# Value products of the attention as three rounded products, with scores and projections issued between them

**Profile.** How to read it: one execution, slowest core, us unless ns; L and a number is a source line. 1 busy time by engine, 2 the same in 40 slices (tenths; PEclk the granted TensorE clock), 3 DMA queues, 4 the chain that set the end, 5 groups by cost and what they waited for, 6 DMA issues and landing times.

```text
span 2192.3 us, 26368 instructions
## 1 busy us (share of the span) xinstructions
PE 2110.8 (96%) x10319; PEld 1373.3 (63%) x10319; DVE 875.9 (40%) x1246; ACT 564.0 (26%) x998; POOL 4.7 (0%) x8
## 2 busy tenths in 40 slices
PE   7999999999999999999999899998999989998986
PEld 5787888888887777888888545353534444444432
DVE  4762667666676665346333301112020302021114
ACT  4263432222246664113222511010101110011102
POOL 0000000000000000000000000000000000000000
PEclk9999999999999999999999999999999999999999
DMA  9948675887760001533422799999999999999998
GB/s 364 385 162 297 231 259 200 318 305 280 281 231 25 25 1 57 178 131 128 164 87 87 309 392 408 426 426 428 427 427 427 428 428 427 427 428 427 426 422 308
DMA packets 144063, 634.81 MB, mean 290 GB/s; under 512 B 11986, under 2 KB 29544, under 8 KB 112756
## 3 DMA queue, kind: packets, MB, share of 16 engines
q1 hardware_dynamic: 139348, 625.38, 72.5%
q10 hardware_dynamic: 4640, 8.40, 1.0%
HBM read 621.15 MB, written 12.58 MB: 289 GB/s over the span
## 4 chain that ended last, share of the span: by engine, by line
PE 84%; DMA 12%; DVE 2%; ACT 1%; issue 0%; SPq 0%; DVEq 0%; ACTq 0%
PE bank L804 24%; PE bank L1311 23%; PE bank L806 13%; DMA e_wide<-in_w_e_up 10%; PE bank L1283 5%; PE bank L990 5%; PE bank L864 3%; PE bank L1083 3%; PE bank L1303 1%; PE bank L1071 1%; DMA e_slot<-in_w_e_down 1%; PE bank L1304 1%; PE bank L769 1%; PE bank L1293 1%; PE bank L1195 1%
## 5 line engine op out<-in xcount | busy, mean ns | idle before, releaser
L1311 PE MATMUL bank<-e_wide,xgT 128*64 128x512 f32 x1456 | 404.5, 606 | 42.7 <-DMA e_wide<-in_w_e_up 26.4
L1492 ACT ACTIVATE w_hi<-stage 128x1024 fp32r<-128x1024 f32 (+1 forms) x168 | 175.4, 1044 | 594.5 <-PE bank L804 339.8
L1918 DVE TENSOR_TENSOR w_lo<-stage,w_hi 128x1024 fp32r<-128x1024 f32 (+1 forms) x168 | 202.4, 1205 | 302.6 <-ACT w_hi L1492 302.0
L1311 PEld LDWEIGHTS bank<-e_wide,xgT 128*64 128x64 f32 x1456 | 130.8, 139 | 285.1 <-issue 284.2
L1311 PE MATMUL bank<-e_slot,xgT 128*64 128x512 f32 x584 | 207.0, 598 | 0.0
L1311 PE MATMUL bank<-e_wide,heT 128*64 128x512 f32 x672 | 167.4, 594 | 0.0
L804 PE MATMUL bank<-hT_hi,w_hi 128*128 128x512 f32 x512 | 159.1, 392 | 0.0
L804 PE MATMUL bank<-hT_lo,w_hi 128*128 128x512 f32 x512 | 157.9, 390 | 0.0
L804 PE MATMUL bank<-hT_hi,w_lo 128*128 128x512 f32 x512 | 157.7, 389 | 0.0
L2490 DVE TENSOR_TENSOR x<-x,bank 128x512 f32<-128x512 f32 x128 | 79.6, 682 | 191.8 <-PE bank L1304 190.3
L1993 DVE SCALAR_TENSOR_TENSOR ada_acc<-ada_tile,siluc,ada_acc 128x1024 f32<-128x1024 f32 x116 | 148.8, 1282 | 6.7 <-DMA ada_tile<-in_w_ada 1.0
(11 more groups left out here) (363 smaller groups left out, 2961.4 us busy)
## 6 DMA issues: line engine op xcount, KB each, us to landing
e_wide<-in_w_e_up SPq DMA_DIRECT2D x49, 2048.0 KB, 17.3
e_wide<-in_w_e_gate SPq DMA_DIRECT2D x42, 2048.0 KB, 15.1
e_wide<-in_w_e_down SPq DMA_DIRECT2D x42, 2048.0 KB, 17.2
ada_tile<-in_w_ada SPq DMA_DIRECT2D x156, 512.0 KB, 5.8
stage<-in_w_in SPq DMA_DIRECT2D x96, 512.0 KB, 6.6
e_slot<-in_w_e_gate SPq DMA_DIRECT2D x43, 1024.0 KB, 16.4
e_slot<-in_w_e_down SPq DMA_DIRECT2D x41, 1024.0 KB, 17.1
e_slot<-in_w_e_up SPq DMA_DIRECT2D x30, 1024.0 KB, 10.8
```

The lines of the kernel that those rows point to most:

```text
L1311: last = mm(acc[h][64 * e:64 * e + 64, :], stationary(e), weights(h, e), start=first, stop=end)
L1492: A(w_hi[:, c % NSPLIT, :, 0:width], stage[:, c % NSTAGE, :, 0:width], ACT.Copy).then_inc(hi_ready, 1)
L1918: V.tensor_tensor(w_lo[:, c % NSPLIT, :, 0:width], stage[:, c % NSTAGE, :, 0:width], w_hi[:, c % NSPLIT, :, 0:width].bitcast(F32), ALU.sub ...
```

**Old kernel.**

| what | before |
| --- | --- |
| median time of three executions | 2192.13 us |
| lowest and highest | 2192.0, 2192.78 us |
| span of the profiled execution | 2192.3 us |
| TensorE busy (matmul) | 2110.8 us, 96%, 10319 instructions |
| VectorE busy | 875.9 us, 40%, 1246 instructions |
| ScalarE busy | 564.0 us, 26%, 998 instructions |
| granted TensorE clock in 40 slices | 9 tenths or more in each |
| DMA traffic in the slices of the experts (from the 24th on) | 392 to 428 GB/s, but for the last with 308 |
| DMA traffic in the slices of the attention (13th to 16th) | 25, 25, 1, 57 GB/s |
| chain that ended last, by engine | PE 84%, DMA 12%, DVE 2%, ACT 1% |

**Computes.**

```python
def _mla_attention(qn, qr, kn, kr, v):
    def block(args):
        qn_b, qr_b = args
        s = (jnp.einsum('bhqd,bhkd->bhqk', qn_b, kn) + jnp.einsum('bhqr,bkr->bhqk', qr_b, kr)) * scale
        p = jax.nn.softmax(s, axis=-1).astype(v.dtype)
        return jnp.einsum('bhqk,bhkd->bhqd', p, v)
...
def _gqa_attention(q, k, v):
    def block(q_b):
        s = jnp.einsum('bngqd,bnkd->bngqk', q_b, k) * scale
        p = jax.nn.softmax(s, axis=-1).astype(v.dtype)
        return jnp.einsum('bngqk,bnkd->bngqd', p, v)
...
def _layer(...):
    h = _rmsnorm(x, g_mix) * (1 + sc1) + sh1
    z = h @ w_in                       # latents, GQA q/k/v, gates
    o_a, o_b = ...                     # the two attentions
    merged = sigmoid(gate_a) * (o_a @ w_br_a) + sigmoid(gate_b) * (o_b @ w_br_b)
    x = x + gt1 * (merged @ w_out)
    return x + gt2 * expert_choice_ffn(...)   # 16 experts
```

**Change tried.**

- The value products become three fp32r products each (hi x hi, lo x hi, hi x lo). ScalarE writes `pT_hi` from PSUM (`probs_hi`), VectorE `pT_lo` by a subtraction (`probs_lo`), where VectorE alone copied `pT` before. The values are kept in two parts too: `v_hi` and `v_lo` for every two MLA heads, `vg_hi` and `vg_lo` once for the GQA heads.
- The order on TensorE changes: the next GQA head's first two blocks of scores go between the value products of the current GQA head, the next step's first projection between those of the MLA head; the transposes of the next GQA queries go ahead of the unrotated scores; in the even steps after the first the key products go before the query products. ScalarE and VectorE are reordered to match, and the normalisation is done in two halves.
- The new buffers lie in the weight ring, so four of the first eight weight chunks of the branch projections are loaded after the last value product instead of before the attention.

```diff
-        v_sb = at("A", 74 * KB, "v_sb", [P, T, 2, DH])
-        pT = at("A", 70 * KB, "pT", [P, 2, S])
+        v_hi, v_lo = at("A", 74 * KB, "v_hi", [P, T, 2, DH], F32R), at("ring", 28 * KB, "v_lo", [P, T, 2, DH], F32R)
+        vg_hi, vg_lo = at("ring", 16 * KB, "vg_hi", [P, T, KVG * DH], F32R), at("ring", 20 * KB, "vg_lo", [P, T, KVG * DH], F32R)
+        pT_hi, pT_lo = at("A", 70 * KB, "pT_hi", [P, 2, S], F32R), at("ring", 24 * KB, "pT_lo", [P, 2, S], F32R)
         qg_hi, qg_lo = at("A", 14 * KB, "qg_hi", [P, S], F32R), at("A", 46 * KB, "qg_lo", [P, S], F32R)
         kn_hi, kn_lo = at("A", 30 * KB, "kn_hi", [P, S], F32R), at("A", 62 * KB, "kn_lo", [P, S], F32R)
...
+
+        def keys_first(i):
+            return 1 if i and i % 2 == 0 else 0
 
...
-                else:
+                elif c8 + AHEAD < 12:
                     load_branches(c8 + AHEAD - 8, c8 + AHEAD - 7)
                 load_ada_at(11, c8)
-            load_branches(AHEAD, 8)
...
+            sp.wait_ge(pv_done, 4 * (HM + HG))
+            load_branches(4, 8)
             sp.wait_ge(o_lo, HM + HG)
...
-            def project(i):
+            def queries(i):
+
+                pe.wait_ge(hw_lo, split_of(i, "uq"))
+                split_product(query_bank(i), by_k(4, lambda k: three(uq_hi[:, k, :], uq_lo[:, k, :], cqT_hi[:, k, :], cqT_lo[:, k, :])),
+                              True, True).then_inc(proj_done, 1)
+
+            def project_first(i):
 
                 pe.wait_ge(pro_ready, QUERY[i] + 1)
                 if i % 2 == 0:
                     pe.wait_ge(hw_lo, split_of(i, "uqr"))
                     split_product(bank[5][:, :], by_k(4, lambda k: three(uqr_hi[:, k, :, :], uqr_lo[:, k, :, :], cqT_hi[:, k, :], cqT_lo[:, k, :])),
                                   True, True).then_inc(proj_done, 1)
-                    if i:
-                        pe.wait_ge(o_lo, 2 * i)
-                pe.wait_ge(hw_lo, split_of(i, "uq"))
-                split_product(query_bank(i), by_k(4, lambda k: three(uq_hi[:, k, :], uq_lo[:, k, :], cqT_hi[:, k, :], cqT_lo[:, k, :])),
-                              True, True).then_inc(proj_done, 1)
+                else:
+                    queries(i)
+
+            def project(i):
+
+                if i == 0:
+                    queries(i)
                 pe.wait_ge(hw_lo, split_of(i, "uk"))
                 if i:
                     pe.wait_ge(pT_ready, 8 * i)
@@ -1018,6 +1032,9 @@
                     pe.wait_ge(ada_col_ready, ADA_BLOCKS - 1)
                 split_product(bank[7][:, :], by_k(2, lambda k: three(uk_hi[:, i % 2, k, :], uk_lo[:, i % 2, k, :],
                                                                      ckvT_hi[:, k, :], ckvT_lo[:, k, :])), True, True).then_inc(proj_done, 1)
+                if keys_first(i):
+                    pe.wait_ge(o_lo, 2 * i)
+                    queries(i)
 
             def values_two(i):
 
...
                 elif kt == 1:
                     pe.wait_ge(proj_lo, rests(a // 2 + 1))
                 if kt == 0:
@@ -1073,24 +1090,43 @@
                 last.then_inc(pT_done, 1)
 
             def times_v(a, kt):
-                pe.wait_ge(pT_ready, 4 * a + kt + 1)
+                pe.wait_ge(pT_rounded, 4 * a + kt + 1)
                 if kt == 0:
+                    if a == 0:
+                        pe.wait_ge(values_rest, 1)
+                    elif a % 4 == 1:
+                        pe.wait_ge(values_rest, 2 * (a // 4) + 3)
                     if a % 4:
                         pe.wait_ge(o_lo, a)
                     else:
-                        pe.wait_ge(proj_lo, rests(a // 2) + 5)
-                v = v_sb[:, kt, a // 2 % 2, :] if a % 2 else zg[:, kt, (HG + KVG + a // 8) * DH:(HG + KVG + a // 8 + 1) * DH]
-                mm(bank[4][:, :], v, pT[:, kt % 2, :], start=kt == 0, stop=kt == 3).then_inc(pv_done, 1)
+                        pe.wait_ge(proj_lo, rests(a // 2) + 5 + keys_first(a // 2))
+                if a % 2:
+                    hi, rest = v_hi[:, kt, a // 2 % 2, :], v_lo[:, kt, a // 2 % 2, :]
+                else:
+                    cols = slice(a // 8 * DH, (a // 8 + 1) * DH)
+                    hi, rest = vg_hi[:, kt, cols], vg_lo[:, kt, cols]
+                mm(bank[4][:, :], hi, pT_hi[:, kt % 2, :], start=kt == 0, stop=False)
+                mm(bank[4][:, :], rest, pT_hi[:, kt % 2, :], start=False, stop=False)
+                pe.wait_ge(pT_ready, 4 * a + kt + 1)
+                mm(bank[4][:, :], hi, pT_lo[:, kt % 2, :], start=False, stop=kt == 3).then_inc(pv_done, 1)
 
             def attend_rest(a):
                 times_v(a, 0)
                 probs_t(a, 2)
                 times_v(a, 1)
                 probs_t(a, 3)
+                if a % 2 == 0 and a < 2 * HM - 2:
+                    gqa_scores(a // 2 + 1, (0,))
                 times_v(a, 2)
+                if a < 2 * HM - 2:
+                    if a % 2:
+                        project_first(a // 2 + 1)
+                    else:
+                        gqa_scores(a // 2 + 1, (1,))
                 times_v(a, 3)
 
             gqa_scores(0, range(4))
+            project_first(0)
             for i in range(HM):
                 project(i)
                 if i % 2 == 0:
@@ -1101,19 +1137,21 @@
                 rope_scores(i)
                 probs_t(2 * i, 0)
                 probs_t(2 * i, 1)
-                nope_scores(i)
                 if i < HM - 1:
                     if i % 2 == 0:
-                        pe.wait_ge(proj_hi, rests(i) + 6)
+                        pe.wait_ge(values_rest, i + 3)
                     elif i == 3:
                         pe.wait_ge(pro_ready, KEYS1 + 1)
+                    else:
+                        pe.wait_ge(proj_lo, rests(i) + 1)
                     transpose_item(QUERY[i + 1], 5, head_columns(i + 1))
+                nope_scores(i)
                 attend_rest(2 * i)
                 if i < HM - 1:
-                    gqa_scores(i + 1, (0, 1))
+                    gqa_scores(i + 1, (2,))
                     probs_t(2 * i + 1, 0)
                     probs_t(2 * i + 1, 1)
-                    gqa_scores(i + 1, (2, 3))
+                    gqa_scores(i + 1, (3,))
                     attend_rest(2 * i + 1)
 
             def gate_row(q, diag):
...
                 b = a % 2
-                act.wait_ge(rinv_seq, a + 1)
-                for qb in range(4):
+                act.wait_ge(rinv_seq, 2 * a + half + 1)
+                for qb in (2 * half, 2 * half + 1):
                     last = A(probs[b][:, qb, :], probs[b][:, qb, :], ACT.Copy, scale=rsum[:, b, 4 + qb:5 + qb])
-                last.then_inc(p_ready, 1)
+                if half:
+                    last.then_inc(p_ready, 1)
+
+            def probs_hi(a, kt):
+
+                act.wait_ge(pT_done, 4 * a + kt + 1)
+                if 4 * a + kt >= 2:
+                    act.wait_ge(pv_done, 4 * a + kt - 1)
+                A(pT_hi[:, kt % 2, :], bank[6 + kt % 2][:, :], ACT.Copy).then_inc(pT_rounded, 1)
 
             def output_hi(a):
...
+                if keys_first(i):
+                    A(kn_hi[:, :], bank[7][:, :], ACT.Copy).then_inc(proj_hi, 1)
+                else:
+                    A(qn_hi[:, :], bank[4 + i % 2][:, :], ACT.Copy).then_inc(proj_hi, 1)
                 if i == 0:
...
                         act.wait_ge(sig_out[b], 16 * 9)
-                exponentials(2 * i + 1, 12, range(3))
                 if i < HM - 1:
                     item_hi(QUERY[i + 1])
+                    exponentials(2 * i + 1, 12, (0, 1, 2))
+                    probs_hi(2 * i, 2)
+                    exponentials(2 * i + 1, 12, (3,))
+                    normalise(2 * i + 1, 0)
+                    probs_hi(2 * i, 3)
+                    normalise(2 * i + 1, 1)
                 else:
+                    exponentials(2 * i + 1, 12, (0, 1))
+                    probs_hi(2 * i, 2)
+                    exponentials(2 * i + 1, 12, (2,))
+                    probs_hi(2 * i, 3)
+                    exponentials(2 * i + 1, 12, (3,))
                     hi(N_BR + 1, 1)
-                exponentials(2 * i + 1, 12, (3,))
-                normalise(2 * i + 1)
+                    normalise(2 * i + 1, 0)
+                    normalise(2 * i + 1, 1)
                 output_hi(2 * i)
                 if i < HM - 1:
-                    exponentials(2 * i + 2, i + 1, range(4))
-                    normalise(2 * i + 2)
-            hi(N_BR + 2, 2)
+                    exponentials(2 * i + 2, i + 1, (0,))
+                probs_hi(2 * i + 1, 0)
+                probs_hi(2 * i + 1, 1)
+                if i < HM - 1:
+                    exponentials(2 * i + 2, i + 1, (1,))
+                else:
+                    hi(N_BR + 2, 2)
+                probs_hi(2 * i + 1, 2)
+                if i < HM - 1:
+                    exponentials(2 * i + 2, i + 1, (2,))
+                probs_hi(2 * i + 1, 3)
+                if i < HM - 1:
```

(122 more changed lines are left out.)

**Effect.** The kernel needs nearly the same time, 0.44% more.

The kernel became slower: 2203.47 us in the median of four executions (2202.19 to 2204.62) against 2192.45 us (2192.0 to 2193.66) for the kernel before, a ratio of 1.0044 with a 95% interval of 1.0032 to 1.0056. The profiled execution took 2204.62 us, the longest of the four; its span is 2202.7 us.

What follows compares the result with a forecast made beforehand. TensorE was taken to bound the kernel from about 650 to 866 us. Saving 11 us less 1.5 left 9.5; 2 to 3 us of covered waits were added and 2 taken back, giving 2183 us, between 2173 and 2194.

Steps and rivals of the forecast that it cites:

- The saved work: Value products on TensorE: three fp32r products take 0.69 us against 0.86 plain, saving 11 us over 64 products.
- changes of form: TensorE, fp32r product after float32 transposes: 0.32 us instead of 0.23, about one more per head in 16 heads, some 1.5 us.
- The failed step: the waits: Attention heads: 2 to 3 us of waiting covered, 2 us taken back for ScalarE's added copies and program order.
- old waits: Value products' weight loads waited 19.3 us for the probabilities' copy; scores and projections between products should cover 2 to 3 us.
- Its other side: ScalarE, nearly full, rounds probabilities late: 1.2 us more in each of 16 heads, ending at 2202 us; chance of slower 0.16.
- The late weight chunks: Branch projections' weights: the four chunks loaded late should land behind the last head's products; no cost was counted.
- the 9.5 us expected: TensorE's value products: what is left of the 11 us saved after some 1.5 us for changes of form.
- Passing on to the end: After the attention: TensorE's saving moves every later stage forward, through branch and output projections and expert weight loads; no separate size.

**Why the prediction was wrong.**

**The main cause.** The change put the rounding of the transposed probabilities on ScalarE, behind a call that waits for something later: in every second step ScalarE first rounded the rotated query weights, and for that it waited 2.85 us for the first block of unrotated scores. The probabilities, whose transposes had started at 678.05 us, were rounded only from 680.85 us; VectorE's subtractions, its maxima, the exponentials and then TensorE waited in turn. Those three steps grew from 29.91 to 32.30 us. With that one call moved behind the roundings and nothing else changed, they took 30.17 us, and the kernel 1.0011 times the time of before (1.0002 to 1.0020) instead of 1.0044 (1.0032 to 1.0056): three quarters of the loss by the times. In the traces these steps account for 6.4 of the 10.4 us.

**The saved work: right, and a little larger.** The prediction counted 0.86 us for a plain value product and 0.69 us for three rounded ones. In the trace after they take 0.68 us. So the saving is there: some 11 us over 64 products. The 1.5 us taken off for changes of form were a misreading: the 0.32 us behind float32 transposes come from a start that is recorded early, and four transposes with the product behind them took 0.68 us, of which the transposes hold 0.44 us. The Trainium skill, "FP8 and Floating Point Precision", in its notes on TensorE's precision, says that a true float32 product makes four passes through the array. The trace is near that with 0.86 against 0.23 us, 3.7 times.

**The failed step: the waits.** The prediction said that ScalarE, with 64 more roundings of about 0.6 us, would be busy for 23 to 27 of 30 us, that its program order "could hold up TensorE", and took back 2 us for that, against 2 to 3 us of old waits that the new order would cover. A rounding took 0.59 us, and ScalarE was busy for 22 of 30 us in the mean, less than feared. But it is not its busy share that held up TensorE, it is what stood ahead of the roundings in its order. The seven steps of the attention loop up to the start of the last one grew by 5.8 us together instead of shrinking; with the work saved in them (56 products of 0.18 us, about 10 us), waits of about 16 us had come in, where the prediction had netted them at nothing. The profile shows some 9 us of it as idle time of TensorE (busy for 178.7 of the 180 us from 650 to 830 us before, for 169.6 after); the rest lies in longer distances between starts whose records overlap (687.68 to 688.06 us, for one, 0.38 instead of 0.23 us, without recorded idle time). In the kernel's code the call (the rounding of the query weights with its wait for the scores) stood directly ahead of the place where the new roundings were put, and the trace before held its wait: 2.41 us in the step looked at. Reading that one wait together with the order of the calls would have shown the place.

**Its other side: the kind right, the number in part luck.** The prediction priced the way in which the kernel ends slower at 2202 us: late roundings, 1.2 us in every head. The time was 2203.47 us, and the mechanism was late roundings; but they were late mostly in three steps, by order and not because ScalarE was full, and 3.8 us of the loss in the trace came from a late load, which the prediction had at nothing. That the number came out so near is luck in that respect.

**The late weight chunks: wrong in the place looked at.** The prediction said that the four chunks loaded after the last value product should land behind the last head's products. They did. What came late was the load behind them in the queue, the gate tile that VectorE needs to empty the banks: it landed 10.2 us after its issue, and the multiplication by it started at 885.40 us, while TensorE stood idle for 1.69 us. With two chunks loaded earlier and the gate tile ahead of the other two, the stretch up to the output products went from 159.8 us back to the 156.0 us of before, and the kernel to 1.0032 times the time of before (1.0019 to 1.0044). In times that is some 2.6 us: with the query weights' call moved as well, the ratio went from 1.0011 to 0.9999 (0.9990 to 1.0008).

**Where the expected gain went.** With both mends (the query weights rounded later, the loads reordered) the kernel takes the time of before, so the saved work of some 10 us is still eaten. From the start of the unrotated scores to the next transposes TensorE has 8.6 us of work (707.3 to 715.9 us in the fastest of the kernels tried, without a wait). The way from those scores over maxima, exponentials and normalisation took longer after the change: 9.5 us in an even step (711.6 to 721.1 us) and 11.7 us in an odd one (679.3 to 691.0 us). Before, it took 8.8 us (677.4 to 686.2 us), and TensorE came to those transposes after 9.2 us (686.6 us), just behind it. So the work taken off TensorE turned into waits for that chain, which had got more calls. With the fourth rounding taken ahead of the normalisation, part of TensorE's wait moved to the transposes that need its end (0.49 us), which points to the chain as what sets the pace there. With two maxima taken ahead of the subtraction for the queries of the next GQA head and the third rounding ahead of two of the four exponentials besides, the seven steps shortened by another 2.3 us, and the kernel took 0.9986 times the time of before (0.9977 to 0.9995): then 3 of the 9.5 us expected are gained. TensorE still waited 0.61 us for the end of the normalisation in the step looked at; how much of that could be had is open.

**Passing on to the end: right.** The prediction said that what the attention saves or loses moves every later stage. The first product of the second branch block lay 9.4 us later than before and the end 10.4 us; with both mends and the shorter chain it lay 4.4 us earlier and the end 4.2 us.

**What to carry to other kernels.**

When a change moves work from one engine to another, read the calls that will stand ahead of it in that engine's order, with what each waits for; the busy share does not tell it, and the place of one call that waits 2.85 us made the difference between 1.0044 and 1.0011 here. Some 10 us of work taken off TensorE gained nothing here until the chain on the other engines was made shorter too. And when a load is delayed, look at the loads behind it in the same queue as well as at the load itself.

**What the runs showed of the hardware.**

After the idle time of 1.7 us at the start of the second branch block the granted clock of TensorE fell in the profiled execution of the kernel after. Windows of that trace (length, then busy us by engine, granted clock, DMA share, GB/s):

```profile
886.00:888.00 2.00, 1.76 (x7) 1.09 (x7) 2.00 (x4) 0.00 (x0) 0.00 (x0) 0.97 1.06 388
888.00:890.00 2.00, 2.00 (x6) 1.61 (x6) 2.00 (x3) 0.00 (x0) 0.00 (x0) 0.50 1.05 384
890.00:892.00 2.00, 2.00 (x7) 1.58 (x7) 0.16 (x1) 0.00 (x0) 0.00 (x0) 0.67 1.03 331
```

A clock of 0.50 is the lower of its two levels, 1.2 GHz. Two products took 1.02 us from start to start there (887.88 to 888.90) instead of 0.46 us, and the stretch lost about 1.7 us by it. With the query weights' call moved, TensorE was idle for 1.59 us at the same place and the clock stayed at 1.00; there the late gate tile cost 158.07 - 155.95 = 2.1 us and not 3.8 us. So about the same short wait is paid for twice in one execution and once in another. What decides it was not tried.
